# The place of the halo tile's transposes, and what chunk 7's input weights wait for, in a hybrid decoder layer

### What does this kernel compute?

```python
x = layer_norm(ALPHA * x + 0.5 * swiglu_ffn(x, ffn1...), ln1_g, ln1_b)
u = x @ w_in + b_in                      # 2048 -> 1024 q, 128 k, 128 v, 1024 conv a, 1024 conv gate
q, k, v, conv_in = split(u)
attn_out = sliding_window_attention_with_sinks(q, k, v, sinks)     # 16 heads of 64, window 128
a, gate = split(conv_in)
h = a * sigmoid(gate)
h = causal_depthwise_conv(h, taps=31) + dw_b
conv_out = silu(layer_norm(h, conv_ln_g, conv_ln_b))
mixed = concat([attn_out, conv_out]) @ w_out + b_out
x = layer_norm(ALPHA * x + mixed, ln2_g, ln2_b)
x = layer_norm(ALPHA * x + 0.5 * swiglu_ffn(x, ffn2...), ln3_g, ln3_b)
```

### What does the change do?

Two edits. On TensorE the transposes of the halo tile stand behind the first column group of both query units instead of behind that of unit 0 alone, and ScalarE moves its eviction of the second group ahead of the affine to match. On GpSimd, the two loads of chunk 7's input weights are issued once the store of chunk 5 to `scr` has landed, not once the last of its four shifted copies has; for the other chunks the wait stays.

```diff
@@ pe_program
             q_group(0, 0, 0)
+            q_group(1, 0, 1)
             turn(1, 0)
-            q_group(1, 0, 1)
             q_group(0, 1, 0)
             q_group(1, 1, 1)
             PE.wait_ge(aff_a, (1, 0)); PE.wait_ge(aff_v, (1, 0))
@@ act_program
             ev_q(0, 0)
+            ev_q(1, 0)
             affine(1, 0, xb, 0, C_LN1G, C_LN1B)
-            ev_q(1, 0)
@@ pool_program
                     if g == 0 and 1 <= c <= 6:
-                        POOL.wait_ge(h4_in[(c - 1) % 2], (c - 1, 1))
+                        if c == 6:
+                            POOL.wait_ge(scr_in[1], (5, 1))
+                        else:
+                            POOL.wait_ge(h4_in[(c - 1) % 2], (c - 1, 1))
                         load(("cg", c + 1)); load(("ca", c + 1))
```

### What did one profiled run look like?

The page is one execution under the profiler, slowest core; times in us unless marked ns, Lnnn a source line. Parts: engine busy times, 40 slices in busy tenths (PEclk is TensorE's granted clock), DMA queues, the critical chain, the costliest instruction groups (busy, mean ns, idle before and its releaser), DMA issues.

```text
span 2396.3 us, 33423 instructions; the slowest of 8 cores (2390.8 to 2396.3 us)
## 1 busy us (share of the span) xinstructions
PE 2340.6 (98%) x13256; PEld 1203.1 (50%) x13256; DVE 712.3 (30%) x1368; ACT 421.1 (18%) x1032; POOL 175.8 (7%) x305
## 2 busy tenths in 40 slices
PE   7999999999999999999999999999999999999997
PEld 3665456545664566545555445444444444444443
DVE  0111211121112211478775545342210220121128
ACT  0000000000000000455655435000000000000013
POOL 1000000000000000000022300000000000000000
PEclk9999999999999999999999999999999999999999
DMA  8885047512752166116356661764066317523723
GB/s 137 158 173 115 13 64 112 88 28 36 116 90 50 19 108 107 33 57 133 64 104 123 120 151 51 127 118 93 11 106 115 60 22 129 99 42 56 127 50 138
DMA packets 50553, 212.15 MB, mean 89 GB/s; under 512 B 5728, under 2 KB 8800, under 8 KB 42336
## 3 DMA queue, kind: packets, MB, share of 16 engines
q0 software_dynamic: 37872, 165.30, 42.0%
q1 hardware_dynamic: 12528, 44.70, 5.9%
HBM read 360.51 MB, written 14.75 MB: 157 GB/s over the span
## 4 chain that ended last, share of the span: by engine, by line
PE 87%; DVE 4%; ACT 3%; DMA 2%; issue 2%; POOL 0%; SPq 0%; DVEq 0%; ACTq 0%; POOLq 0%
PE ps L340 53%; PE ps L356 24%; PE ps L565 4%; PE ps L436 1%; PE ps L531 1%; DMA H<-scr 1%; DVE stt L952 1%; ACT e L693 1%; ACT xb L654 1%; DMA wring<-w1u 1%; ACT junk L645 1%; PE ps L401 1%; DMA scr<-hch 1%; DVE s L967 0%; PE ps L367 0%
## 5 line engine op out<-in xcount | busy, mean ns | idle before, releaser
L340 PE MATMUL ps<-xg,wring 128*128 128x384 bf16 x4016 | 654.9, 326 | 1.6 <-DMA wring<-w1u 1.6
L340 PE MATMUL ps<-M,wring 128*128 128x512 bf16 x2816 | 608.6, 379 | 0.0
L340 PEld LDWEIGHTS ps<-xg,wring 128*128 128x128 bf16 x4016 | 393.3, 98 | 263.1 <-issue 3.7
L356 PE MATMUL ps<-dring,hT 128*128 128x512 bf16 x2312 | 500.0, 379 | 0.0
L804 DVE TENSOR_TENSOR hT<-sil,ps 128x384 bf16<-128x384 f32 (+1 forms) x220 | 133.8, 608 | 1127.4 <-PE ps L340 1113.4
L340 PEld LDWEIGHTS ps<-M,wring 128*128 128x128 bf16 x2816 | 275.5, 98 | 331.7
L636 ACT ACTIVATE sil<-ps 128x384 f32<-128x384 f32 (+1 forms) x220 | 117.4, 533 | 1661.5 <-PE ps L340 1640.8
L356 PEld LDWEIGHTS ps<-dring,hT 128*128 128x128 bf16 x2312 | 226.2, 98 | 272.5
L821 DVE SCALAR_TENSOR_TENSOR r<-ps,r 128x512 f32<-128x512 f32 x272 | 186.6, 691 | 374.0 <-PE ps L356 373.5
L356 PE MATMUL ps<-dlast,hT 128*128 128x512 bf16 x680 | 148.4, 379 | 0.0
L531 PE MATMUL ps<-xb,wring 128*128 128x352 bf16 x768 | 120.6, 315 | 0.4 <-DMA wring<-win 0.4
(11 more groups left out here) (126 smaller groups left out, 1066.0 us busy)
## 6 DMA issues: line engine op xcount, KB each, us to landing
wring<-w2g POOLq DMA_DIRECT2D x44, 512.0 KB, 6.4
wring<-w2u POOLq DMA_DIRECT2D x44, 512.0 KB, 6.4
wring<-w1g POOLq DMA_DIRECT2D x43, 512.0 KB, 6.5
wring<-w1u POOLq DMA_DIRECT2D x43, 512.0 KB, 7.4
wring<-win POOLq DMA_DIRECT2D x26, 512.0 KB, 6.9
dring<-w1d POOLq DMA_DIRECT2D x8, 1408.0 KB, 17.0
dring<-w2d POOLq DMA_DIRECT2D x8, 1408.0 KB, 15.7
r<-xr SPq DMA_DIRECT2D x9, 1024.0 KB, 6.9
```

What stands on the lines that cost most here:

```text
L340: i = e.matmul(bank[b][:, 0:n], w[:, k, :], ffn_input(F, g, k), start=(k == 0), stop=(k == KC - 1))
L356: i = e.matmul(bank[b][:, :], hT[F.f][:, c, col:col + 128], w[:, c, :], start=(c == 0), stop=(c == nb - 1))
```

### How fast was the old version?

| | |
|---|---|
| time, median of 2 runs | 2408.01 us (2399.56 to 2416.45) |
| the profiled execution | 2397.33 us |
| its span, slowest core (core 2) | 2396.3 us |
| spans of the eight cores | 2390.8 to 2396.3 us |
| mean granted TensorE clock of the cores | 0.995 to 0.997 |
| TensorE (PE) busy | 2340.6 us, 98% |
| VectorE (DVE) busy | 712.3 us, 30% |
| ScalarE (ACT) busy | 421.1 us, 18% |
| GpSimd (POOL) busy | 175.8 us, 7% |
| chain of work that ended last | PE 87%, DVE 4%, ACT 3%, DMA 2%, issue 2% |

### Did it help?

The kernel needs nearly the same time, 0.49% less.

| | before | after |
|---|---|---|
| median of all executions | 2412.8 us (42) | 2392.29 us (43) |
| executions in the lower level, below 2405 us | 20, median 2398.9 us | 36, median 2392.2 us |
| executions in the upper level, 2412 to 2422 us | 11, median 2414.7 us | 1, at 2421.4 us |
| profiled execution, spans of the cores | 2390.8 to 2396.3 us | 2385.1 to 2391.2 us |

The ratio is 0.9951 with the 95% interval 0.9937 to 0.9965, some 11.8 us less. The table splits it: the lower level falls by 6.7 us. The mean falls by 11.7 us, from 2404.8 to 2393.0, and the other 5.0 us come from an upper level, which held 11 of 31 executions of before and 1 of 37 of after.

What follows compares the result with a forecast made beforehand. TensorE was taken to set the pace where the change acts. Savings of 3.0 + 1.1 + 0.4 = 4.5 us, taken off the lower part of the 2397.33 to 2416.45 us spread with room left above, gave 2398 us, between 2389 and 2411.

Steps and rivals of the forecast that it cites:

- The pause itself: TensorE idle 3.00 us after the first query group, awaiting the normalised halo tile; a 3.62 us query group fills it: 3.0 us.
- VectorE's slack: VectorE's first score step in attention had been idle for 3.77 us, so it can begin 3 us earlier.
- The lower clock right behind the pause: Granted clock 0.57 for 4 us slows query matmuls (0.7 us) and transposes (0.4 us); about 1.1 us comes back.
- The weight loads: Chunk 7's weights, issued 1.64 us after GpSimd was free; issued at once, they cover TensorE's 0.42 us wait: 0.4 us.
- The danger that the forecast named: Earlier weights share DMA engines with chunk 5's shifted copies; first taps wait, attention swallows the query gain: near 2410 us.

### Why was the prediction right in direction and too small?

It forecast 2398 us, between 2389 and 2411, within 2% with a chance of 0.98, from a sum of 4.5 us. The time is 2392.29 us and the ratio 0.9951, so the direction and the class were right and the range held. The range held in part by its width: it reached over both levels in which the kernel before runs, without the forecast having explained them. The sum was too small: measured are about 11.8 us in the mean, and 6.7 us between the lower levels, 2398.9 and 2392.2 us.

The main cause of the gain is that the halo tile's transposes stand behind one more query group, which fills TensorE's pause of 3.0 us. This gained in three ways.

- The pause itself, forecast at 3.0 us. Right: it is gone on every core, the query group fits the gap, and the transposes find their input ready. With the transposes moved alone, cores at the usual clock became 4.5 us shorter; with the pause put back into the finished change they became 4.7 us longer. The gain also gets through the attention steps, as the forecast had argued from VectorE's slack.
- The lower clock right behind the pause, forecast at 1.1 us. Right in mechanism, on some cores: in the profiled execution of the kernel before five cores show it and three have a granted clock of 1.00 behind the same pause. From the first query to the first v matmul the cores took 19.02 us in the mean before and 14.71 us after. Of these 4.3 us, 3.0 are the pause and 0.9 the clock (the three cores at 1.00 took 18.13 us, and with the pause filled by added matmuls all eight took 18.1); 0.4 more went with the pause at the full clock too. On core 2, which the forecast had read, the clock cost 1.4 us and not 1.1: it took 3 x 3.62 = 10.86 us as the time of 48 query matmuls at the full clock, and they take 10.52. The granted clock is 0.50 for some us behind a longer pause of 6.4 us, and 1.00 through most of the kernel. The Trainium skill (TensorE: Matmul & The Clock Gate, Part 1) has the array at 1.2 GHz after idle time and at 2.4 GHz when busy. The trace agrees for these two levels.
- The step that failed was to put the clock's whole cost at those 1.1 us, read from one execution. Behind the pause a pair of cores (0 and 1, 2 and 3, 4 and 5 or 6 and 7) often stands at a granted clock of 0.81 for some 165 us and is then about 19 us longer (2413.0 us against 2394.1 us on the same chip). One such fallen pair is enough to put the slowest core near 2415 us. The two times given beforehand, 2399.56 and 2416.45 us, were one execution of each level; the forecast read them as a spread, took its base from the lower one, and asked for no reason. In the comparison 11 of 31 executions of before were in the upper level and 1 of 37 of after; that is the other 5.0 us.

What shows that the moved transposes do this: with them moved alone 1 of 28 pairs fell, with the weight loads changed alone 19 of 44, and with neither 25 of 64, all on one chip; the ratios were 0.9927 and 1.0007. On a second chip no pair of before fell in 76, and there the full change was worth only 0.9972.

How much of the rarer falling is owed to the closed pause, and how much to the new order behind it, is not shown. On a third chip, where 26 of 76 pairs of the kernel before fell, both counted. With the transposes ahead of every query group the pause grew to 6.4 us and 17 of 20 pairs fell; with that pause filled by 29 matmuls in the same order, 2 of 40. With a pause of 6.5 us ahead of both query groups, in the order of the change, it was 4 of 40, fewer than in the kernel before, whose pause is half as long. The two kernels that would have told them apart at the pause of 3.0 us, the old order with the pause filled and the finished change with the pause put back, ran on the second chip, where nothing fell in the kernel before.

The weight loads were forecast at 0.4 us, from one core's wait of 0.42 us. That was too small, though they are the lesser part. Over eight cores each of the kernel before, the one with the transposes moved alone and the one with the 3 us pause filled, TensorE waited 1.0 us in the mean for chunk 7's weights (23.3 us in 24 core traces). Over four kernels with the earlier loads it was 0.3 us (8.2 us in 32). One core of the kernel before waited 2.1 us, and one with the transposes moved alone 3.1 us. Issued without a wait, the loads did not cover all of it: one core of the finished change still waited 1.8 us. Changed alone, the loads took 0.7 us off cores at the usual clock, where the kernel's own time was unclear, 1.0007 (0.9988 to 1.0025). With the new order and the pause put back, they left the cores 1.3 us below the kernel before. The danger that the forecast named, that earlier loads delay the shifted copies until the query gain is swallowed, did not come. Taken one by one, the transposes (4.5 us) and the loads (0.7 us) make 5.2 us, and together they take 6.0 us off the cores on the second chip and 6.7 us off the slowest core in the comparison; the rest was not isolated.

What stays open: what decides whether a pair falls, as a pause of 6.5 us ahead of two query groups brought down only 4 of 40 pairs, though the clock fell to 0.50 behind it too; and why one chip never fell with the kernel before. Filling the 3 us pause with added matmuls won 0.9 us of clock that did not reach the end. In its profiled execution TensorE waited 0.8 us a core longer for chunk 7's weights than in the kernel before, which would account for it, but no run tests this.

### What carries over to other kernels?

Two levels in a kernel's times, some 16 us apart here, are a property of the kernel as much as of the chip: look at the granted clock of each core in each of them before a change is priced from one profiled execution. Close TensorE's short pauses by moving independent matmuls into them: the pause of 3 us was worth 4.5 us on cores that did not fall, and a core that fell behind it was 19 us longer still. What the other engines do as TensorE comes back may matter as well; that was not isolated. Judge such a change by how many executions of many fall, on more than one chip, for the same change was 0.9972 on one and 0.9927 (its main part alone) on another.

### What did the hardware show that was not expected?

The granted clock has a level of 0.81 besides 0.50 and 1.00, which is neither 1.2 nor 2.4 GHz, but 0.81 x 2.4 = 1.9 GHz. It came in stretches of about 165 us (1075 to 1240 us with the weight loads changed alone, and 1240 to 1405 us in the kernel with the 6.4 us pause filled), in pairs of cores: the profiled execution with the weight loads alone had cores 6 and 7 at 0.982 and 0.984 over the span and cores 4 and 5 at 0.995 and 0.996. In single executions of one kernel, with the transposes ahead of every query group, two, three or all four pairs fell.

The Trainium skill (TensorE: Matmul & The Clock Gate, Part 1) describes a peak-current limit of 13/16 of the clock, 1.95 GHz, that takes a whole die once three of its cores run dense matmuls. The level of 0.81 agrees with 13/16. The rest does not agree here: in the profiled execution with the weight loads alone all eight cores ran dense matmuls at 1.00 from 200 to 1000 us, and what fell at about 1075 us was half a die, behind a pause and the restart after it. The measurement decides; that the stretch is this limit was not shown.
